# Mamba-2 chunks: the decay sums kept on four partition groups, their spread over rows alternating between two 32-row tiles and two banks

## The diff under test

`w_in`'s last 32 columns, `dt_bias`, `a_log` and the reset mask are repeated four times, so that `DT` and `AC` come out on all 128 partitions, as four copies of 32 rows; the instructions that make them are as many as before. In `seg`, products 0 and 2 of a step read copy 0 (rows 0 to 31) and products 1 and 3 read copy 1 (rows 32 to 63); the two kinds write two different banks, 4 and 5 for even q and 6 and 7 for odd q. As banks 4 and 5 first hold the transposed B and C times B, `seg(0)` now waits until ScalarE and VectorE have read them.

```diff
@@ stage_mamba_project
-                    s.activation(DT[0:MH, :], b[0:MH, :], ACT.Identity, bias=k.param("dt_bias")[0:MH, :]).then_inc(*act_did.tick("t", n))
+                    s.activation(DT, b, ACT.Identity, bias=k.param("dt_bias")).then_inc(*act_did.tick("t", n))
@@ stage_mamba_decay
+    AC4, DT4 = k.at(MB["AC"], T), k.at(MB["DT"], T)
...
-            s.activation(t1, DT, ACT.Abs).then_inc(*act_did.tick("abs"))
+            s.activation(A, k.param("a_log"), ACT.Exp)
+            s.activation(t1, DT4, ACT.Abs).then_inc(*act_did.tick("abs"))
...
-            v.tensor_tensor_scan(AC, k.const("reset_m", slice(0, MH)), t2, 0.0, ALU.mult, ALU.add).then_inc(*vec_did.tick("ac"))
+            v.tensor_tensor_scan(AC4, k.const("reset_m"), t2, 0.0, ALU.mult, ALU.add).then_inc(*vec_did.tick("ac"))
@@ stage_mamba_scan
                 def seg(q):
+                    if q == 0:
+                        pe.wait_ge(*act_did.at("bt", c))
+                        pe.wait_ge(*vec_did.at("cb", c))
                     if q >= 2:
                         pe.wait_ge(*vec_did.at("seg", c, q - 2))
                     for i in range(4):
-                        h = 4 * q + i
-                        ins = mm(k.ps[0:n, 6 + q % 2, i * P:i * P + n], k.const("ident")[0:MH, h:h + 1].to_broadcast([MH, n]),
-                                 AC[:, tok], start=True, stop=True)
+                        r = slice(MH * (i % 2), MH * (i % 2) + MH)
+                        h = MH * (i % 2) + 4 * q + i
+                        ins = mm(k.ps[0:n, 4 + q % 2 * 2 + i % 2, i // 2 * P:i // 2 * P + n], k.const("ident", r)[:, h:h + 1].to_broadcast([MH, n]),
+                                 AC[r, tok], start=True, stop=True)
                     ins.then_inc(*pe_did.tick("seg", c, q))
...
-                        ins = v.tensor_scalar(SEG[q % 4][0:n, i, 0:n], k.ps[0:n, 6 + q % 2, i * P:i * P + n],
+                        ins = v.tensor_scalar(SEG[q % 4][0:n, i, 0:n], k.ps[0:n, 4 + q % 2 * 2 + i % 2, i // 2 * P:i // 2 * P + n],
                                               TM[0:n, 3 + c, 4 * q + i:4 * q + i + 1], 0.0, ALU.subtract, ALU.min)
@@ pack_panels, pack_params
-            columns(d["mamba_w_in"][0])
+            w = d["mamba_w_in"][0]
+            columns(np.concatenate([w[:, :-MH], np.tile(w[:, -MH:], (1, 4))], 1))
...
-        out[0:MH, PARAM_COLS[name][0]] = d[f"mamba_{name}"][0]
+        out[:, PARAM_COLS[name][0]] = np.tile(d[f"mamba_{name}"][0], 4)
```

More of the change, by code:

```diff
@@ L97, in make_constants @@
     reset[TP::TS] = 0
-    add("reset_m", np.tile(reset, (32, 1)))
+    add("reset_m", np.tile(reset, (P, 1)))
     add("causal", np.where(p[None] <= p[:, None], 0.0, NEG))
@@ L2215, in stage_mamba_decay @@
     o = MB["REST"]
-    t1, ends, dg, A = k.at(o, T, rows=MH), k.at(o + T, 10, rows=MH), k.at(o + T + 16, 10, MH, rows=MH), k.at(o + 2 * T + 64, 1, rows=MH)
-    t2 = k.at(o + 3 * T, T, rows=MH)
+    t1, ends, dg, A = k.at(o, T), k.at(o + T, 10, rows=MH), k.at(o + T + 16, 10, MH, rows=MH), k.at(o + 2 * T + 64, 1)
+    t2 = k.at(o + 3 * T, T)
     with nc.Block() as block:
@@ L2221, in _ @@
             s = nc.scalar
-            s.activation(A, k.param("a_log")[0:MH, :], ACT.Exp)
-            s.activation(t1, DT, ACT.Abs).then_inc(*act_did.tick("abs"))
+            s.activation(A, k.param("a_log"), ACT.Exp)
+            s.activation(t1, DT4, ACT.Abs).then_inc(*act_did.tick("abs"))
             act.wait_ge(*act_did.at("abs"))
@@ L2241, in _ @@
             vec.wait_ge(*act_did.at("ln"))
-            v.scalar_tensor_tensor(DT, DT, 0.0, t1, ALU.max, ALU.add).then_inc(*vec_did.tick("dt"))
+            v.scalar_tensor_tensor(DT4, DT4, 0.0, t1, ALU.max, ALU.add).then_inc(*vec_did.tick("dt"))
             vec.wait_ge(*vec_did.at("dt"))
-            v.tensor_scalar(t2, DT, A, -1.0, ALU.mult, ALU.mult).then_inc(*vec_did.tick("da"))
+            v.tensor_scalar(t2, DT4, A, -1.0, ALU.mult, ALU.mult).then_inc(*vec_did.tick("da"))
             vec.wait_ge(*vec_did.at("da"))
-            v.tensor_tensor_scan(AC, k.const("reset_m", slice(0, MH)), t2, 0.0, ALU.mult, ALU.add).then_inc(*vec_did.tick("ac"))
+            v.tensor_tensor_scan(AC4, k.const("reset_m"), t2, 0.0, ALU.mult, ALU.add).then_inc(*vec_did.tick("ac"))
             vec.wait_ge(*vec_did.at("ac"))
@@ L2290, in stage_mamba_scan @@
     prompt_out = k.sem("ssm_prompt_out")
-    XBC, Y, AC = k.at(MB["XBC"], 24, T), k.at(MB["Y"], MT, T), k.at(MB["AC"], T, rows=MH)
+    XBC, Y, AC = k.at(MB["XBC"], 24, T), k.at(MB["Y"], MT, T), k.at(MB["AC"], T)
     TM, EE = k.at(MB["TM"], 9, MH), k.at(MB["EE"], 10, MH)
```

## What the kernel has to compute

```python
def step(h, inp):
    x_q, dt_q, b_q, c_q = inp
    acum = jnp.cumsum(dt_q * a_gr, axis=1)                 # decay sums, one per head and token
    seg = acum[:, :, None] - acum[:, None, :]              # token i against token j, for each head
    lmat = jnp.exp(jnp.where(causal, seg, -jnp.inf))
    xdt = x_q * dt_q[..., None]
    cb = jnp.einsum('bign,bjgn->bijg', c_q, b_q)
    y = jnp.einsum('bijgr,bjgrp->bigrp', cb[..., None] * lmat, xdt)
    y = y + jnp.einsum('bign,bgrpn->bigrp', c_q, h) * jnp.exp(acum)[..., None]
    to_end = jnp.exp(acum[:, -1:] - acum)
    h = h * jnp.exp(acum[:, -1])[..., None, None] \
        + jnp.einsum('bjgn,bjgrp->bgrpn', b_q, xdt * to_end[..., None])
    return h, y
# around it: zxbcdt = x @ w_in; dt = softplus(zxbcdt[..., -32:] + dt_bias); A = -exp(a_log)
```

## Where the time went without the edit

| what | value |
|---|---|
| time, median of 3 runs | 2908.47 us (2906.17 to 2911.52) |
| the profiled execution | 2908.68 us, its span in the trace 2906.9 us |
| TensorE busy over the span | 2450.1 us (84%) |
| VectorE, ScalarE, GpSimd busy | 1603.5, 1067.2, 194.7 us |
| chunk 0, 1718 to 1751 us: TensorE busy, granted clock | 28.65 of 33 us, 0.63 |
| chunk 1, 1751 to 1792 us: TensorE busy, granted clock | 36.24 of 41 us, 0.71 |
| chunk 2, 1792 to 1818 us: TensorE busy, granted clock | 16.77 of 26 us, 0.66 |

### Profiler output for the unedited kernel

How to read it: one execution, slowest core, us unless ns; L and a number is a source line. 1 busy time by engine, 2 the same in 40 slices (tenths; PEclk the granted TensorE clock), 3 DMA queues, 4 the chain that set the end, 5 groups by cost and what they waited for, 6 DMA issues and landing times. The chain is left out here.

```text
span 2906.9 us, 48463 instructions
## 1 busy us (share of the span) xinstructions
PE 2450.1 (84%) x20967; PEld 2207.6 (76%) x20967; DVE 1603.5 (55%) x2377; ACT 1067.2 (37%) x1796; POOL 194.7 (7%) x197
## 2 busy tenths in 40 slices
PE   6948959998736999989998988589997965977999
PEld 5827939998624787779998966179997934967998
DVE  5466465634272677756434845365536547556643
ACT  4432224433312444435424631044433451323532
POOL 0020030000010000000000123400000002021000
PEclk8969979999857999999999966589998987978999
DMA  4210014444101221124443420523442310012442
GB/s 162 102 44 32 7 45 144 145 145 174 49 0 35 75 69 60 54 73 156 149 145 120 146 76 15 202 87 138 152 145 103 131 44 31 4 49 86 147 146 104
DMA packets 44419, 275.67 MB, mean 95 GB/s; under 512 B 5248, under 2 KB 5280, under 8 KB 14128
## 3 DMA queue, kind: packets, MB, share of 16 engines
q1 hardware_dynamic: 43968, 271.95, 26.2%
q0 software_dynamic: 240, 0.64, 0.1%
HBM read 256.33 MB, written 16.24 MB: 94 GB/s over the span
## 5 line engine op out<-in xcount | busy, mean ns | idle before, releaser
L316 PE MATMUL banks<-rounded,rounded 128*128 128x320 f32 x3184 | 1007.4, 316 | 134.8 <-ACT rounded L325 60.9
L317 PE MATMUL banks<-rounded,rounded 128*128 128x320 f32 x3184 | 992.7, 312 | 0.0
L318 PE MATMUL banks<-rounded,rounded 128*128 128x320 f32 x3184 | 992.3, 312 | 0.0
L306 DVE TENSOR_TENSOR rounded<-weight_ring,rounded 128x1024 fp32r<-128x1024 f32 x398 | 487.4, 1228 | 514.8 <-ACT rounded L299 514.4
L316 PEld LDWEIGHTS banks<-rounded,rounded 128*128 128x128 f32 x3184 | 606.5, 190 | 148.3 <-issue 63.0
L317 PEld LDWEIGHTS banks<-rounded,rounded 128*128 128x128 f32 x3184 | 606.7, 191 | 3.8
L318 PEld LDWEIGHTS banks<-rounded,rounded 128*128 128x128 f32 x3184 | 606.2, 190 | 0.0
L299 ACT ACTIVATE rounded<-weight_ring 128x1024 fp32r<-128x1024 f32 x398 | 420.3, 1059 | 407.6 <-PE banks L318 382.4
L1007 PE MATMUL banks<-arena 64*64 64x64 f32 x4032 | 139.7, 222 | 23.8 <-PEq L850 21.3
L1007 PEld LDWEIGHTS banks<-arena 64*64 64x64 f32 x4032 | 129.5, 138 | 30.1 <-issue 28.0
L501 ACT ACTIVATE arena<-banks 128x320 f32<-128x320 f32 x128 | 55.9, 437 | 233.4 <-PE banks L318 233.4
(11 more groups left out here) (375 smaller groups left out, 3185.5 us busy)
## 6 DMA issues: line engine op xcount, KB each, us to landing
weight_ring<-in_panels SPq DMA_DIRECT2D x206, 1024.0 KB, 4.8
arena<-in_pages SPq DMA_DIRECT2D x64, 320.0 KB, 3.4
arena<-in_ssm SPq DMA_DIRECT2D x8, 1024.0 KB, 8.2
out_ssm_sample<-arena SPq DMA_DIRECT2D x8, 1024.0 KB, 5.5
arena<-in_wkv SPq DMA_DIRECT2D x2, 2048.0 KB, 8.9
out_wkv_sample<-arena SPq DMA_DIRECT2D x4, 1024.0 KB, 3.8
consts<-in_consts SPq DMA_DIRECT2D x1, 1675.5 KB, 9.6
residual<-in_x SPq DMA_DIRECT2D x1, 1280.0 KB, 5.5
```

The source lines that it names most:

```text
L306: self.k.nc.vector.tensor_tensor(self.k.w_lo[:, i % SPLIT], self.raw(i), self.k.w_hi[:, i % SPLIT].bitcast(F32), ALU.subtract)\
L316: mm(out, hi, x_hi, start=start, stop=False)
L317: mm(out, hi, x_lo, start=False, stop=False)
L318: return mm(out, lo, x_hi, start=False, stop=stop)
```

## Measured

Run time stayed within half a per cent, down by 0.29%.

Over 11 runs of each kernel the changed one takes 2898.59 us (median, 2894.27 to 2901.39) and the kernel before 2906.17 us (2901.47 to 2911.52). The ratio is 0.9971 with a 95% interval of 0.9962 to 0.9981: by this ratio 8.4 us less, between 5.5 and 11.0, while the two medians lie 7.6 us apart. The 2906.17 us are a new median of the kernel before, over all 11 of its runs.

A forecast was written before the change was run, and what follows sets the result against it. TensorE was taken to set the pace. Savings of 4.8 + 4.8 + 1.5 us for chunks 0, 1 and 2, less 0.3, gave 10.8; 2908.5 - 10.8 = 2897.7 us, predicted as 2898, range 2893 to 2904.

The forecast's parts named there:

- TensorE sets the pace: Steady part of a chunk: TensorE has no gap, while VectorE needs only 1.13 + 0.61 us of these three.
- The spread would fall to 1.05 us: Spread of chunks 0 and 1: from 2.01 to 1.05 us, 0.95 less per step, 4.8 us per chunk over five steps.
- The likeness to a later loop of the kernel: Elsewhere two 32-row tiles and two banks pass two 512-column records in 0.43 us; one 128-column spread record takes about 0.25.
- Chunk 2 would save only 0.3 us a step: Chunk 2: the spread may shrink from 1.11 to 0.65 us, but VectorE comes near, so 1.5 us saved in all.
- The later first spread hides behind GpSimd: Start of each chunk: the first spread's new wait hides behind GpSimd's 3.61 us product, but for perhaps 0.3 us in chunk 1.
- The repeated rows of the decay stage cost nothing: Decay stage: the repeated rows add no time, as the columns stay the same.
- The rival, weight loads that don't overlap, 2915 us: Spread: nothing gained, first spreads about 1 us late, clock at half in the state sums, about 2915 us; chance of slower 0.04.
- A higher granted clock could add up to 3 us: Steady stretches of the chunks: a higher granted clock could add up to 3 us to the saving.

## Looking back

### Why the prediction was right, with three terms mis-sized

Forecast were 2898 us, within 2893 to 2904, and 10.8 us saved. Measured were 2898.59 us and 8.4 us saved (5.5 to 11.0), against a kernel before whose median over more runs came out at 2906.17 us instead of 2908.47. That the time is met within 1 us is luck in part: the forecast started 2.3 us too high and took off more than was measured.

- **The main cause.** The kernel is faster because the products of the spread (`seg`, 32 rows deep) now lie in two 32-row tiles and run at the same time, in a loop where TensorE has no idle time. A step's spread fell from 2.01 to 1.15 us and the loop of chunk 0 from 3.05 to 2.20 us. With the second bank and the new wait kept but all products in one row tile, the spread was back at 2.00 us and the time at 1.0014 of the kernel before (0.9999 to 1.0029). What is shown is the effect of the tile given a second bank; a second tile with one bank was not run.
- **TensorE sets the pace and still does.** This was right. The next spread or outputs start without a gap in chunks 0 and 1; VectorE waited 1.39 us before its subtraction and now waits 0.55.
- **The spread would fall to 1.05 us, as the outputs take, 0.95 us less per step.** The mechanism was right, the size too large: it takes 1.15 us, 0.86 less. The spread's eight records start 0.375 us apart at first and then every 0.213 us, and 0.35 us pass from the last start to the next group: 0.375 + 6 x 0.213 + 0.35 = 2.0 us. In pairs that is 0.375 + 2 x 0.213 + 0.35 = 1.15 us; four intervals went, 4 x 0.213 = 0.85 us. The outputs have the same form with a first interval of 0.267 us, and that difference of 0.11 us is what the forecast left out when it took the outputs' time for the spread. The outputs' weights are 64 columns wide, the spread's 128; chunk 1's products with the carried state, 128 rows deep and with weights 128 wide, have 0.375 us too. The width fits, but no run varied it alone. So chunks 0 and 1 saved 4.2 and 4.1 us where 4.8 each were forecast.
- **The likeness to a later loop of the kernel, which alternates two 32-row tiles and two banks: two 512-column records in 0.43 us.** The likeness was right, but the two rates set side by side were at different clocks: that row has a granted clock of 1.00 (1824.6 to 1825.6 us), the spread 0.50. At 1.00 the state sums of chunk 1, with one tile, take 3.70 us for eight 512-column records and start one every 0.43 us, so there too two went in the time of one.
- **Chunk 2 would save only 0.3 us a step, 1.5 us, as VectorE comes near.** Too small. Its spread fell from 1.04 to 0.62 us, close to the forecast 0.65, and VectorE kept up: the loop went from 1.66 to 1.24 us, 0.42 us a step, 2.1 us in all. VectorE's instructions of 0.85 and 0.46 us overlap a little, so they fit into 1.24. In chunk 2 VectorE has no slack left: it shows no idle time in the loop any more, where it waited 0.43 us a step before.
- **The later first spread hides behind GpSimd.** Right, and the 0.3 us set aside for it in chunk 1 was not needed. With the wait taken off the first spread (banks exchanged between even and odd steps), the spread started 3.2 instead of 5.0 us after chunk 1's first transpose and the first outputs came at 9.24 instead of 9.25 us. From GpSimd's product to the first outputs it was the same in all three chunks with and without the wait, 4.98, 4.90 and 4.44 us.
- **The repeated rows of the decay stage cost nothing.** Right: the stage takes 25.7 us before and after.
- **The rival, weight loads that don't overlap, 2915 us.** It didn't happen: the eight loads of a spread took 1.78 us before and 0.93 after. A part of it shows where the second tile is taken away and the wait stays: the first outputs of chunk 1 then come 1.7 us later than in the kernel before.
- **A higher granted clock could add up to 3 us.** It stayed at 0.50 (1.2 GHz) in the steady stretches of all three chunks.

The sum of the trace, 4.2 + 4.1 + 2.1 = 10.4 us, lies near the forecast 10.8 because its errors offset each other: 1.3 us too much for chunks 0 and 1, 0.6 too little for chunk 2, and 0.3 set aside for nothing. The timed 8.4 us has an interval that holds both; the runs can't tell 8 from 10.8.

The Trainium skill, "TensorE: Matmul & The Clock Gate", in its part on packing small matmuls with row and column tiling, says that products in different row groups run concurrently with starts about 4 ns apart; the trace agrees in kind, with 7 ns. The same part says that matmuls start and end strictly in program order. By that rule two tiles used in blocks, products 0 and 1 in one and 2 and 3 in the other, would overlap only at the border, at about 1.8 us a spread (an estimate); measured in that kernel were 1.16 to 1.17 us. With the tiles in turn, as in the changed kernel, its eight records could overlap at the three borders between products only, at 0.375 + 3 x 0.213 + 0.35 = 1.4 us (an estimate), and 1.15 was measured. Both hold for the order of the source, as the compiled order was not looked at; by it the measurements don't bear the rule out.

### What to carry to other kernels

Where a loop is paced by TensorE and its products are only 32 rows deep, a copy of the operand on a second group of 32 partitions, with a second bank, let two of them run together. Whether the second bank is needed was not measured. The copies cost nothing here: the instructions that make them are as many and work on the same columns, and their stage takes 25.7 us with and without them. Expect the streams to halve, not the group: of a group's 2.0 us only the later intervals between starts went, four of seven, and the 0.375 us ahead of the second start and the 0.35 us behind the last stayed. Before counting a new wait as a loss, look at who releases the first consumer.

### What the runs showed of the hardware

- Two 32-row tiles needn't alternate in the source of the program. With the tile changed once per step the spread took 1.16 to 1.17 us, with alternation 1.15 us; the records start in pairs in both, 14 and 7 ns apart.
- Changing between the spread (32 rows deep) and the outputs (128 rows) has a price of its own: 0.35 us pass from the last start to the next group, though a record goes every 0.213 us inside one, and the first interval of the next group is longer as well. Where two groups of outputs stand together, in chunk 0 of the kernel before, their starts run on at 0.213 us, and sixteen records take 1.98 us while eight alone take 1.12. Which of the differences between the two groups (depth, width of the weights, tiles) sets this price was not taken apart.

```profile
1741.53 1.98 PE L2372 MATMUL banks<-arena 128*64 128x128 f32 x16
```

- TensorE was busy without a gap for over 20 us at the lower clock in chunk 1 before (1764 to 1786 us, granted clock 0.50) with the spread, half its time, 32 rows deep; the clock rose to the upper level (2.4 GHz) between 1786 and 1787 us, after the last spread, with only 128-row products left. In the changed kernel the clock rose between 1775 and 1776 us, again after the last spread. What made it rise is not shown.
